# Mixer tail of a two-layer diffusion trunk: half of the last input panel placed behind the keys and recurrence products, the last branch turned by groups

### What is the reference?

```python
u = h @ P['w_in'][l]
rq, rk, rv, rg, nq, nk, nv, hq, hf_f, hf_b, hi, hgate, mg = jnp.split(u, SPLITS, axis=-1)
...
o_f, sh_f = hgrn2_scan(gq, -jnp.expm1(lf_f), gi, lf_f, s_hg0[:, 0])
o_b, sh_b = hgrn2_scan(flip(gq), -jnp.expm1(lf_b), flip(gi), lf_b, s_hg0[:, 1])
hg_o = rmsnorm(o_f + flip(o_b), P['hg_norm'][l].reshape(HG_HEADS, HG_DV)).reshape(B, T, BR_WIDTH) * jax.nn.silu(hgate)
br = jnp.stack([ret_o, na_o, hg_o], axis=0)
proj = jnp.einsum('nbtw,nwd->btnd', br, P['w_br'][l])
gates = jax.nn.sigmoid(mg.reshape(B, T, N_BRANCH, D_MODEL))
out = jnp.sum(gates * proj, axis=2) @ P['w_o'][l]
```

### What does the change do?

The second half of panel 17 is taken by token groups. TensorE does group 0, then turns the keys, makes the recurrence's output for both groups, and then does group 1 of the panel. After it the last branch is turned for group 0, the new state's products are made, and the branch is turned for group 1. The turned keys go to another buffer (`f_suf` in place of `q_lev`). ScalarE copies the keys first, then takes the squares, the high part of the branch of group 0 and the gate of panel 17; its split of unit 42 (output slab 0, first half), which stood behind the panel's gate, comes after the high part of the branch of group 1. VectorE does each group's mean square and normalization together. The projection of the last branch waits for the gate of panel 16 in group 0 and of panel 17 in group 1.

```diff
--- before.py
+++ after.py
@@ -260,6 +260,7 @@
         b_prex, q_lev, k_lev = (u2[:, i * D:(i + 1) * D] for i in range(3))
         hatt = u2[:, 4 * D:5 * D].rearrange("p (u t) -> p u t", u=8)
         hnear = u2[:, 3 * D:3 * D + 8 * STRIP].rearrange("p (u t) -> p u t", u=8)
+        keys_turned = f_suf
 
         act_s = u[:, 0:2 * W].rearrange("p (t c) -> p t c", t=2)[:, :, 0:FS]
         act_v = u[:, D:2 * D].rearrange("p (b t c) -> p b t c", b=2, t=2)
@@ -1021,6 +1022,14 @@
                 act.wait_ge(brt_done, 4 * l + n + 1)
                 A(bt_hi.rearrange("p g k t -> p g (k t)"), ps[:, bank:bank + 2, :], ACT.Copy).then_inc(brt_hi, 1)
 
+            def recurrence_squares(l, g):
+
+                act.wait_ge(ho_done, 2 * l + g + 1)
+                for h in range(H):
+                    ins = A(f_pre[:, (4 * g + h) * HD:(4 * g + h + 1) * HD], ps[:, 6 + g, h * HD:(h + 1) * HD], ACT.Square,
+                            accum_out=hss[:, 4 * g + h:4 * g + h + 1])
+                ins.then_inc(hsq_ready, 1)
+
             def last_branch_hi(l, g):
                 act.wait_ge(brt_done, 4 * l + g + 3)
                 A(bt_hi[:, g].rearrange("p k t -> p (k t)"), ps[:, 6 + g, :], ACT.Copy).then_inc(brt_hi, 1)
@@ -1243,6 +1252,14 @@
                     if j == 16:
                         levels_far(l, 6)
                     mix_split(l, 2 * c + 3)
+                    if j == NWIN - 1:
+                        act.wait_ge(ks_done, l + 1)
+                        A(keys_turned.rearrange("p (b c) -> p b c", b=2), ps[:, 4:6, :], ACT.Copy).then_inc(ks_read, 1)
+                        for g in range(2):
+                            recurrence_squares(l, g)
+                        last_branch_hi(l, 0)
+                        panel(l, j)
+                        break
                     panel(l, j)
                     mix_split(l, 2 * c + 4)
                     if j == 15:
@@ -1275,19 +1292,11 @@
                             ins = A(part, part, ACT.Identity, scale=olb[:, l, c:c + 1], bias=lb[:, l, c:c + 1])
                         ins.then_inc(t_read_act, 1)
 
-                for g in range(2):
-                    act.wait_ge(ho_done, 2 * l + g + 1)
-                    for h in range(H):
-                        ins = A(f_pre[:, (4 * g + h) * HD:(4 * g + h + 1) * HD], ps[:, 6 + g, h * HD:(h + 1) * HD], ACT.Square,
-                                accum_out=hss[:, 4 * g + h:4 * g + h + 1])
-                    ins.then_inc(hsq_ready, 1)
-                act.wait_ge(ks_done, l + 1)
-                A(q_lev.rearrange("p (b c) -> p b c", b=2), ps[:, 4:6, :], ACT.Copy).then_inc(ks_read, 1)
                 act.wait_ge(hst_done, l + 1)
                 act.wait_ge(s_srout, 16 * (l + 1))
                 A(state_out.rearrange("p (b c) -> p b c", b=2), ps[:, 4:6, :], ACT.Copy).then_inc(hst_read, 1)
-                for g in range(2):
-                    last_branch_hi(l, g)
+                last_branch_hi(l, 1)
+                mix_split(l, MIX_UNITS - 4)
                 mix_split(l, MIX_UNITS - 3)
                 merged_hi(l, 0)
                 mix_split(l, MIX_UNITS - 2)
@@ -1438,12 +1447,21 @@
                 for half in range(2):
                     if half == 1 and j == len(MOD_GROUPS[MIX_GROUP[l]]):
                         turn_mod(MIX_GROUP[l], 4, 0)
-                    hi, lo = unit(l, STEP["win", j], half, 4)
                     for g in range(2):
-                        for k in range(4):
-                            ins = product(ps[:, 2 * (j % 2) + g, :], h_hi[:, g, 4 * half + k, :], h_lo[:, g, 4 * half + k, :],
-                                          hi[:, k, :], lo[:, k, :], half == 0 and k == 0, half == 1 and k == 3)
+                        if j == NWIN - 1 and half == 1 and g == 1:
+                            turn_keys(l)
+                            for v in range(2):
+                                recurrence_group(l, v)
+                        ins = panel_group(l, j, half, g)
                     ins.then_inc((mix_half, win_done)[half], 1)
+
+            def panel_group(l, j, half, g):
+
+                hi, lo = unit(l, STEP["win", j], half, 4)
+                for k in range(4):
+                    ins = product(ps[:, 2 * (j % 2) + g, :], h_hi[:, g, 4 * half + k, :], h_lo[:, g, 4 * half + k, :],
+                                  hi[:, k, :], lo[:, k, :], half == 0 and k == 0, half == 1 and k == 3)
+                return ins
 
             def turn_panel(l, q):
 
@@ -1521,7 +1539,7 @@
                 if part == 0:
                     pe.wait_ge(brt_read, 4 * l + g + 3)
                     pe.wait_ge(brt_hi, 4 * l + g + 3)
-                    pe.wait_ge(win_read, NWIN * (l + 1))
+                    pe.wait_ge(win_read, NWIN * l + 17 + g)
                 hi, lo = unit(l, STEP["br", 2], part, 2)
                 for half in range(2):
                     cols = slice(half * 512, (half + 1) * 512)
@@ -2087,22 +2105,9 @@
                 if j == 17:
                     recurrence_out(l)
 
-            def recurrence_out(l):
-
-                pe.wait_ge(lev_read, 8 * l + 8)
+            def turn_keys(l):
+
                 pe.wait_ge(qk_end, l + 1)
-                pe.wait_ge(s_shg, 16 * (l + 1))
-                for g in range(2):
-                    for h in range(H):
-                        hc = slice(h * HD, (h + 1) * HD)
-                        u = 4 * g + h
-                        ins = mm(ps[:, 6 + g, hc], hatt[:, u, :], rv_hi[:, g, hc], start=True, stop=(g == 0))
-                        if g:
-                            mm(ps[:, 7, hc], q_lev[:, hc], state0[:, 0, h, :], start=False, stop=False)
-                            ins = mm(ps[:, 7, hc], q_lev[:, W + h * HD:W + (h + 1) * HD], state0[:, 1, h, :],
-                                     start=False, stop=True)
-                    ins.then_inc(ho_done, 1)
-
                 pe.wait_ge(brt_read, 4 * l + 2)
                 for d in range(2):
                     for h in range(H):
@@ -2110,15 +2115,30 @@
                         ins = nc.tensor.transpose(ps[:, 4 + d, h * P:(h + 1) * P], k_lev[:, a:a + HD], ident)
                 ins.then_inc(ks_done, 1)
 
+            def recurrence_group(l, g):
+
+                pe.wait_ge(lev_read, 8 * l + 8)
+                pe.wait_ge(s_shg, 16 * (l + 1))
+                for h in range(H):
+                    hc = slice(h * HD, (h + 1) * HD)
+                    ins = mm(ps[:, 6 + g, hc], hatt[:, 4 * g + h, :], rv_hi[:, g, hc], start=True, stop=(g == 0))
+                    if g:
+                        mm(ps[:, 7, hc], q_lev[:, hc], state0[:, 0, h, :], start=False, stop=False)
+                        ins = mm(ps[:, 7, hc], q_lev[:, W + h * HD:W + (h + 1) * HD], state0[:, 1, h, :],
+                                 start=False, stop=True)
+                ins.then_inc(ho_done, 1)
+
+            def recurrence_out(l):
+
+                turn_last(l, 0)
                 pe.wait_ge(ks_read, l + 1)
                 for d in range(2):
                     for h in range(H):
                         hc = slice(h * HD, (h + 1) * HD)
-                        ins = mm(ps[:, 4 + d, hc], q_lev[:, d * W + h * HD:d * W + (h + 1) * HD], rv_hi[:, 0, hc],
+                        ins = mm(ps[:, 4 + d, hc], keys_turned[:, d * W + h * HD:d * W + (h + 1) * HD], rv_hi[:, 0, hc],
                                  start=True, stop=True)
                 ins.then_inc(hst_done, 1)
-                for g in range(2):
-                    turn_last(l, g)
+                turn_last(l, 1)
 
             pe.wait_ge(cond_ready, 1)
             for q in range(MOD_FROM[1]):
```

### What does the profiler show before the change?

The page is one execution under the profiler, slowest core; times in us unless marked ns, Lnnn a source line. Parts: engine busy times, 40 slices in busy tenths (PEclk is TensorE's granted clock), DMA queues, the critical chain, the costliest instruction groups (busy, mean ns, idle before and its releaser), DMA issues.

```text
span 1584.3 us, 22123 instructions
## 1 busy us (share of the span) xinstructions
PE 1516.9 (96%) x9087; PEld 1150.6 (73%) x9087; DVE 934.7 (59%) x946; ACT 744.5 (47%) x910; POOL 130.8 (8%) x89
## 2 busy tenths in 40 slices
PE   5999999999999989999998999999999899999987
PEld 2778887777778867788877767767766676666755
DVE  3555599765444564557996754555554455565545
ACT  4534744454333464356445634454454344444434
POOL 2100133200000011003420000000000000000000
PEclk7999999999999999999999999999999999999998
DMA  9875444458776357654443689999999999999993
GB/s 389 351 297 215 159 160 167 166 224 323 276 268 237 133 199 284 239 201 164 162 160 120 226 320 422 421 421 421 421 421 421 412 421 421 420 421 421 422 413 138
DMA packets 56855, 470.35 MB, mean 297 GB/s; under 512 B 6529, under 2 KB 6897, under 8 KB 9393
## 3 DMA queue, kind: packets, MB, share of 16 engines
q1 hardware_dynamic: 54288, 461.27, 73.3%
q0 software_dynamic: 2464, 7.63, 1.3%
HBM read 464.68 MB, written 4.19 MB: 296 GB/s over the span
## 4 chain that ended last, share of the span: by engine, by line
PE 81%; DMA 8%; ACT 5%; DVE 4%; issue 2%; POOL 0%; SPq 0%; POOLq 0%; DVEq 0%; ACTq 0%
PE ps L1386 20%; PE ps L1388 19%; PE ps L1387 19%; PE ps L1868 7%; DMA ring<-in_w_ff 6%; PE ps L1886 3%; PE ps L1355 2%; ACT w_hi L1041 2%; DVE ring_lo L2489 2%; DMA ring<-in_w_in 1%; PE ps L1595 1%; PE ps L1462 1%; PE ps L1497 1%; PE ps L1847 1%; PE ps L1876 1%
## 5 line engine op out<-in xcount | busy, mean ns | idle before, releaser
L2489 DVE TENSOR_TENSOR ring_lo<-ring,w_hi 128x2048 fp32r<-128x2048 f32 x164 | 373.4, 2291 | 162.1 <-ACT w_hi L1041 161.8
L1386 PE MATMUL ps<-ring_lo,h_both 128*128 128x512 f32 x944 | 375.3, 398 | 0.9 <-DVE ring_lo L2404 0.6
L1041 ACT ACTIVATE w_hi<-ring 128x2048 fp32r<-128x2048 f32 x164 | 313.0, 1908 | 53.3 <-PE ps L1388 32.0
L995 ACT ACTIVATE ring_lo<-ring 128x2048 fp32r<-128x2048 f32 x90 | 172.3, 1915 | 158.5 <-PE ps L1388 145.2
L2404 DVE TENSOR_TENSOR ring_lo<-ring,ring_lo 128x2048 fp32r<-128x2048 f32 x74 | 169.1, 2289 | 117.6 <-ACT ring_lo L995 117.0
L1388 PE MATMUL ps<-ring_lo,h_both 128*128 128x512 f32 x592 | 230.8, 390 | 0.0
L1387 PE MATMUL ps<-ring_lo,h_both 128*128 128x512 f32 x592 | 230.6, 389 | 0.0
L1386 PEld LDWEIGHTS ps<-ring_lo,h_both 128*128 128x128 f32 x944 | 178.0, 189 | 46.1 <-issue 9.7
L1868 PE MATMUL ps<-ring,x_light 128*64 128x256 f32 x1408 | 161.7, 382 | 0.0
L1388 PE MATMUL ps<-w_hi,h_both 128*128 128x512 f32 x352 | 137.5, 390 | 0.0
L1387 PE MATMUL ps<-w_hi,h_both 128*128 128x512 f32 x352 | 137.3, 390 | 0.0
(11 more groups left out here) (385 smaller groups left out, 2036.5 us busy)
## 6 DMA issues: line engine op xcount, KB each, us to landing
ring<-in_w_ff SPq DMA_DIRECT2D x297, 1024.0 KB, 12.1
ring<-in_w_in SPq DMA_DIRECT2D x35, 2048.0 KB, 8.7
u<-in_w_mod SPq DMA_DIRECT2D x20, 2048.0 KB, 9.3
ring<-in_w_br SPq DMA_DIRECT2D x6, 2048.0 KB, 8.6
ring<-in_w_o SPq DMA_DIRECT2D x4, 2048.0 KB, 7.8
ring<-in_w_mod SPq DMA_DIRECT2D x3, 2048.0 KB, 12.8
u<-in_w_mod SPq DMA_DIRECT2D x2, 1024.0 KB, 21.4
ring<-in_w_in SPq DMA_DIRECT2D x2, 1024.0 KB, 17.8
```

Of the source, the lines that this page charges most:

```text
L995: A(hi, ring[s][:, half * UNIT:(half + 1) * UNIT], ACT.Copy).then_inc(mix_hi, 1)
L1041: A(part_hi(p, n), ring[slab_slot(n)][:, p * UNIT:(p + 1) * UNIT], ACT.Copy).then_inc(hi_ready[p], 1)
L1386: mm(out, a_hi, b_lo, start=start, stop=False, skip_group_check=True)
L2489: V.tensor_tensor(ring_lo[slot][:, part], ring[slot][:, part], part_hi(p, n).bitcast(F32), ALU.subtract)\
```

### How long did it take before?

| what | value |
|---|---|
| time, median of 3 runs | 1585.37 us |
| the profiled execution's own time | 1586.08 us |
| its span | 1584.3 us |
| TensorE busy (matmuls) | 1516.9 us, 96% of the span |
| VectorE, ScalarE, GpSimd busy | 934.7, 744.5, 130.8 us |
| mean granted clock | 0.988 |
| chain of waits: TensorE, DMA, ScalarE, VectorE | 81%, 8%, 5%, 4% |
| load of a slab of `w_o`, 2048 KB, issue to landing | 7.8 us |
| store of the recurrence state, 512 KB, issue to landing | 3.0 us in layer 0, 5.0 us in layer 1 |
| of all four stores of states, the slowest | 6.6 us |

### What was predicted before the run?

TensorE was taken to bound the stretch: 5.8 us earlier in all, about 2 us kept, less 1 to 1.5 us for layer 0's longer store and less in layer 1, leaving a fraction of a microsecond: 1585.0 us, range 1582.0 to 1588.5.

### Did it help?

About level: a run takes 0.45% more time than it did.

The changed kernel takes 1591.08 us (median of 7 runs, 1590.41 to 1593.57) against 1585.28 us for the kernel before (7 runs, 1584.22 to 1586.52): a ratio of 1.0045, 95% interval 1.0036 to 1.0055, so it is slower, by less than half a per cent. The profiled execution took 1591.08 us, with a span of 1589.3 us (before 1584.3) and a mean granted clock of 0.986 (before 0.988).

What follows compares the result with a forecast made beforehand.

Steps and rivals of the forecast that it cites:

- That two waits go, 2.9 us a layer: Between last panel and last branch product: TensorE's waits of 1.50 us (turned keys) and 1.45 us (branch's low part) go.
- That the next stage hangs on the store's chain, and TensorE's lead is waited away at the turn: At the turn of the merged rows: TensorE's wait grows to about 2 us in layer 0 and 4 in layer 1.
- That the chain moves about 1 us forward: Recurrence state's store: key products end about 0.95 us earlier, so about 1 us a layer can be kept.
- That the load beside it costs the store 1 to 1.5 us in layer 0, and less in layer 1: Output slab 1's later load meets the state's store in its last microseconds: store 1 to 1.5 us longer, less in layer 1.
- That the clock stays up: TensorE's clock in the longer wait at the turn: a lowered clock was named only for the slower outcome, not for 1585.0 us.
- the likeliest case: Whole kernel: a fraction of a microsecond of gain, 1585.0 us; chance of the same time 0.65.
- its way to a slower kernel: Store takes 6.6 us, the longer wait lowers TensorE's clock for some microseconds, kernel ends at 1589.5 us; chance 0.22.
- the way to the other side: The slower outcome: store of 6.6 us and TensorE's clock lowered for some microseconds, 1589.5 us; chance 0.22.
- the 2 us put down for both layers: Store's chain ahead of the turn: about 1 us a layer kept of TensorE's lead, 2 us in all.

### Why was the prediction wrong?

The main cause of the measured 5.8 us (1591.08 against 1585.28) is the store of the recurrence state. ScalarE's split of output slab 0's second half waits for it, VectorE's low part of that split stands ahead of the gating of the last branch, and TensorE's turn of the merged rows waits for the gating. The change made that store slower and TensorE's wait for it long enough to lower its clock. With VectorE's low part and gating swapped, and the slow store left as it is, the changed kernel takes 1577.01 us, a ratio of 0.9949 (0.9932 to 0.9965) to the kernel before. So the chain is the cause, and nothing else in the new order costs as much. The 7 us gained over the kernel before are not all the new order's: the kernel before waited 0.34 and 2.33 us for the same chain, and it was not run with this swap.

- **That two waits go, 2.9 us a layer.** Right. TensorE's waits of 1.5 us for the turned keys and of 1.45 us for the branch's low part are gone in both layers. Without them TensorE reached the last branch's products 3.4 us earlier in layer 0 and 3.5 in layer 1; the half microsecond above the forecast stands in no wait.
- **That the next stage hangs on the store's chain, and TensorE's lead is waited away at the turn.** Right in its mechanism. The wait there was 0.34 and 2.33 us before and is 5.67 and 5.92 us after; 2 and 4 were forecast.
- **That the chain moves about 1 us forward.** Right: the store was issued 1.24 us earlier in layer 0 (2.19 us in the trace, less the 0.95 us lead of that execution), and 1.4 in layer 1, where 0.95 was forecast.
- **That the load beside it costs the store 1 to 1.5 us in layer 0, and less in layer 1.** This step failed, by its size. The store took 6.15 us in layer 0 and not 2.97, 3.2 us more, and 6.4 in layer 1 where it took 5.0. So layer 0's turn of the merged rows came 1.94 us later instead of a fraction of a microsecond earlier, and layer 1's stayed where it was. That the load is what slows the store was then shown: with the load held back until the store had landed, the store took 3.3 and 3.0 us, and the kernel 1582.79 us, a ratio of 0.9988 (0.9979 to 0.9998). The overlap was called the load's last microseconds, and no row of a store beside a load stood behind its price. By the forecast's own figures (the load issued 4.7 us later and 7.8 us long, the store issued 0.95 us earlier) about 4 us of the load were left when the store was issued, more than the 2.97 us that the store had taken. In the run the load took 0.6 us longer than alone in layer 0 and 0.9 in layer 1 (8.4 and 8.7 us for 7.8); the store, a quarter of its size, took 3.2 and 1.4 us longer. The Trainium skill, in "DMA: Bandwidth & Descriptors", section "Queues, rings and completion order", says that each transfer engine takes turns between its queues by packets. The trace agrees as far as it goes: load and store came by two queues with 144 packets each in that stretch, and the store, issued 3.6 us behind the load with a quarter of its bytes, landed only after it, by 1.3 us.
- **That the clock stays up, in the likeliest case.** This failed as well; the prediction had the lower clock only in its way to a slower kernel, at 1589.5 us, together with a store of 6.6 us, and gave slower 0.22. In the trace TensorE idles for 5.67 us, its granted clock falls from 1.00 to 0.50 (2.4 to 1.2 GHz) before the turn starts, and from the turn of one group to that of the next it takes 11.54 and 10.50 us instead of 9.19: 2.35 and 1.31 us lost. So the clock cost 3.7 us of the 5.7 us that the two tails lost, more than the late store itself. With 20 matmuls that nothing reads put into the wait, the kernel took 1588.98 us, and the ratio fell from 1.0045 to 1.0019 (1.001 to 1.0029); in its profiled execution the clock stayed up in one layer and fell in the other, so this gives back only part of the 3.7 us. The Trainium skill, in "TensorE: Matmul & The Clock Gate", Part 1, says that there are two levels only and that activity is what releases the higher one. By that the stretch behind the wait runs at half rate, and the trace agrees: the same eight turns took 1.97 us in place of 1.09.

The likeliest case should have been the sum of what was written down as the way to the other side: the predicted 1585.0 us left out about 1.9 us for the store in layer 0, about 1 us for its longer landing in layer 1, and 3.7 us of clock. With them it would have been about 1591.6, near the 1591.1 measured. That it comes so near is in part luck: the chain also moved 0.6 us further than the 2 us put down for both layers.

Two more points. ScalarE's split of output slab 0's first half, which the change places behind all of that stretch's reads, is not the cause: put back, with the rest of the change kept, the kernel takes 1590.25 us (ratio 1.0033, 1.002 to 1.0046). And the store's wait is not the only thing that hides the new order's gain: with a buffer of its own for the state, so that nothing waits for the store, the changed kernel takes 1579.55 us and the kernel before, with the same buffer, 1580.84 us, which their intervals do not tell apart. There VectorE's two low parts ahead of the gating hold the turn for 1.7 us a layer. What the new order alone is worth with the gating ahead, no run shows, since the kernel before was not run so. An estimate: the swap could give the kernel before its two waits at the turn, 2.7 us, or the 3.7 us that it gained by the buffer, so that 3 to 4 of the 7 us would be the new order's.

What stays open: why the store took 5.0 us in layer 1 of the kernel before, where the load had already ended. The trace shows little traffic there (14 to 27 GB/s from 844.6 to 846.4 us). With a buffer of its own for the state in the kernel before, the same store took 5.4 us, again behind the end of the load; no run isolated the cause.

### What carries over to other kernels?

When a change takes waits away from the busiest engine, follow the next thing that it waits for back to its start. Here that start was a transfer, which an engine's earlier arrival does not hasten, and the way from it to TensorE led only through the order of VectorE's program, so that swapping two instructions turned a loss of 5.8 us into a gain of 7 us. Look at what the change moves on the transfer queues too: a load issued about 4.5 us later (4.5 and 4.4 us in the two layers) met a small store on which a chain hung. A gap that a change opens in TensorE's work is to be priced twice, for its length and, where it is as long as those behind which the clock fell here (2.81 us and more), for the slow stretch behind it.

### What did the runs show of the hardware that was not expected?

- A store of 512 KB beside a load of 2048 KB issued 3.6 us ahead of it took 6.2 to 6.5 us from issue to landing in seven cases of four kernels, and 8.2 in an eighth, against 3.0 to 3.3 us in four cases where the load was out of the way. The load went from 7.8 to 8.4 to 8.8 us, and to 9.1 beside the store of 8.2. Issued 5.0 us behind the load, the store took 4.0 and 4.2 us, and the load 7.7 and 8.0.
- Two stores with no load of a slab beside them took 5.0 and 5.4 us: that of layer 1 in the kernel before, and the same one with a buffer of its own. For most of their last 2 us the transfers moved 33 GB/s or less, where they had moved some 250 to 440 just before. Why is open.
- At the turn of the merged rows the granted clock fell to 0.50 behind waits of 2.81, 3.23, 5.00, 5.21, 5.67 and 5.92 us, and stayed at 1.00 behind waits of 1.53, 1.7, 2.33 and 2.50 us. What it cost did not follow the wait's length: from turn to turn 1.55 us behind 2.81, 1.6 behind 3.23, 2.54 and 2.49 behind 5.00 and 5.21, 2.35 behind 5.67, but 1.31 behind 5.92.
